# RMS factor applied to results, output projection from f32r halves, and feature-major state-space products in a two-block float32 kernel

## The chip, the cores and the metric

The kernel runs on one core of a Trainium2 chip. The metric is the device time of one execution in microseconds (us), lower is better. Of the engines, PE is TensorE (matrix products), DVE VectorE, ACT ScalarE, POOL GpSimd, and SP SyncE, which issues most transfers.

## What is computed

Two transformer blocks, one after the other, on 1,024 tokens of width 1,024, all in float32. The first is a hybrid mixer (latent attention, gated delta rule, pooling) and a mixture of experts. Its mixer ends in `y @ w_out`, 1024x1024 by 1024x1024. The second block, cut to what the change touches:

```python
rms(x, g)  = x * rsqrt(mean(x*x, -1) + eps) * g
swiglu     = (silu(x @ w_gate) * (x @ w_up)) @ w_down      # 1024 -> 2816 -> 1024
h = h + 0.5 * swiglu(rms(h, ffn1_norm), ...)
u = rms(h, mix_norm);  z = u @ w_in                        # q, k, v, s_in, gates
y_ssm = s5_branch(s_in)                                    # 512 columns, 2 directions
h = h + (g_attn * y_attn + g_ssm * y_ssm) @ w_out
h = h + 0.5 * swiglu(rms(h, ffn2_norm), ...)
h = h + (p @ ple_w_proj) * sigmoid(rms(h, ple_norm) @ ple_w_gate)
return rms(h, final_norm)
```

`s5_branch` is a linear recurrence with 64 complex states for each of 32 groups of 16 columns, forward and backward in time.

## The kernel before

The program is a row of stages (class `Stage`). Each is one block with a program for every engine; semaphores order the engines inside it, and at its end all engines meet at a barrier, so that no stage issues a transfer before the last one is over. Activations are feature-major: `hT[:, k]` is the k-th of 8 tiles of 128 features by 1,024 tokens.

A large product is made in one of two ways. In float32 it is one matmul for each 128x128 weight tile and 512 tokens. In "halves" each operand is split into an f32r value (`high`) and the f32r remainder (`low`), and three f32r matmuls (high·high, high·low, low·high) take the place of one in f32. `in_both_types` gives the same memory a float32 and an f32r name; so `hh` ("hT_halves") lies on `hT`, and `ul` ("uT_halves") on `uT`.

The places that the change touches:

- `stage_mix_out` (L1147): the output projection of the first block. One 4 MB transfer brings `w_out`; then 8 token tiles of 16 f32 matmuls (L1173), whose results DVE gates and adds.
- `stage_rms_features` (L1657): ACT squares the 8 feature tiles, PE sums each over the features with a matrix of ones (16 matmuls, L1705), DVE and ACT make the factor r (a square root and a reciprocal, L1713), and DVE multiplies every tile by gain and r (L1717). Where `halves` is given, ACT casts each result (L1691) and POOL subtracts (L1698). Where `keep` is given, `hT` is first stored to DRAM (`h_keep`, 4 MB), as `hh` will lie over it. Called five times: rms1, rms3, rms4 with halves (ahead of ffn1, ffn2, ple), rms2 and rms5 without.
- `stage_split_linear` (L1831): weight tiles of 128 columns come by SP, POOL splits them (L1870, L1872), PE makes the products (L1902, L1903, L1906). 22 tiles in each feed-forward input stage, 8 in ple.
- `stage_ssm` (L2521): in 4 rounds ("quarters") of 128 columns. PE makes `s_in` token-major by 64 f32 matmuls of 128x128 (L2604); DVE meanwhile makes the products of powers (L2722 to L2750), then waits for PE's states. A quarter's DVE work begins when the quarter before is over.

## Time and profile before

| | us |
|---|---|
| median of 3 runs | 5019.47 (5018.53 to 5020.19) |
| the profiled execution | 5018.97 |
| its span in the trace | 5017.2 |
| PE busy | 3986.3 (79%) |
| DVE, POOL, ACT busy | 1364.1, 961.8, 804.6 |

The mean granted clock of PE is 0.897. Times in rows are microseconds from the start of the span. An f32 matmul leaves two records and an f32r matmul one, so that the rows count 2 for each f32 matmul (x256 in L1173 are 128). A matmul's time in a row includes some of its pipeline, so the pace of matmuls is read from their starts. DVE and ACT start an operation of a row when the one before is out or its semaphore comes; what ended an idle time stands in brackets.

### The profile page before, as it was taken

The page shows a single profiled execution, that of the slowest core. Times are in us where ns is not written, and L with a number is a line of the kernel's source. Part 1 is how long each engine was busy: PE and PEld are TensorE (multiplying, and loading weights), DVE is VectorE, ACT ScalarE, POOL GpSimd, SP SyncE. Part 2 cuts the span into 40 slices and gives each one's busy share as a digit, 9 for nine tenths or more (in the row PEclk, how much of TensorE's full clock was granted, in tenths as well). Part 3 has the DMA queues.
Part 4 walks back from the last instruction along what each step waited for, and adds up shares of the span by engine and source line. Part 5 has one row for each costly group of instructions (what it writes and reads, how often), then busy time and mean ns, then how long its engine had stood idle before and what let it go on. Part 6 is the DMA issues. An engine that isn't in the chain of part 4 may idle for free. (4 is left out here: it accounts for less than half of the span.)

```text
span 5017.2 us, 46939 instructions
## 1 busy us (share of the span) xinstructions
PE 3986.3 (79%) x17440; PEld 2937.6 (59%) x17440; DVE 1364.1 (27%) x2709; ACT 804.6 (16%) x1181; POOL 961.8 (19%) x563
## 2 busy tenths in 40 slices
PE   7796888744998279998934674999897699989957
PEld 3444777324444168887723562777665488877735
DVE  0124555251111610001247563223111200012222
ACT  0113333110111300001110111223000100001121
POOL 0001232011110143323303001010212332323231
PEclk9897999875999589999967887999998899999978
DMA  6115000112998211112111001010211211121111
GB/s 241 45 28 215 13 9 1 72 50 57 363 364 310 93 43 49 50 42 75 46 51 29 10 10 43 25 37 11 51 40 61 67 42 50 42 75 46 38 35 49
DMA packets 352547, 373.36 MB, mean 74 GB/s; under 512 B 63269, under 2 KB 291892, under 8 KB 351668
## 3 DMA queue, kind: packets, MB, share of 16 engines
q1 hardware_dynamic: 336998, 315.48, 19.8%
q0 software_dynamic: 9792, 35.55, 2.0%
q10 hardware_dynamic: 5648, 20.97, 1.0%
q8 instruction: 56, 0.92, 0.1%
q14 instruction: 53, 0.43, 0.0%
HBM read 304.63 MB, written 64.97 MB: 74 GB/s over the span
## 5 line engine op out<-in xcount | busy, mean ns | idle before, releaser
L1902 PE MATMUL ffn_in_acc<-hT_halves,ffn_in_w_high 128*128 128x512 f32 x1408 | 550.0, 391 | 100.2 <-POOL ffn_in_w_halves L1872 100.2
L1903 PE MATMUL ffn_in_acc<-uT_halves,ffn_in_w_high 128*128 128x512 f32 x1408 | 549.8, 390 | 0.0
L1906 PE MATMUL ffn_in_acc<-hT_halves,ffn_in_w_halves 128*128 128x512 f32 x1408 | 434.9, 390 | 0.0
L1902 PEld LDWEIGHTS ffn_in_acc<-hT_halves,ffn_in_w_high 128*128 128x128 f32 x1408 | 265.5, 189 | 157.0 <-POOL ffn_in_w_halves L1872 101.9
L1949 DVE TENSOR_TENSOR aT<-aT,ffn_in_acc 128x1024 f32 x44 | 53.7, 1221 | 955.8 <-ACT aT L1946 955.8
L2039 PE MATMUL ffn_out_acc<-uT_halves,ffn_out_w_high 128*128 128x512 f32 x704 | 278.7, 396 | 40.7 <-POOL ffn_out_w_halves L1994 26.1
L1903 PEld LDWEIGHTS ffn_in_acc<-uT_halves,ffn_in_w_high 128*128 128x128 f32 x1408 | 265.5, 189 | 55.1
L1906 PEld LDWEIGHTS ffn_in_acc<-hT_halves,ffn_in_w_halves 128*128 128x128 f32 x1408 | 265.2, 188 | 55.2
L2040 PE MATMUL ffn_out_acc<-uT_halves,ffn_out_w_high 128*128 128x512 f32 x704 | 278.0, 395 | 0.0
L1505 PE MATMUL moe_gu<-moe_w_gate_up,moe_xT 128*128 128x512 f32 x512 | 227.0, 597 | 2.3 <-ACT moe_xT L1548 2.3
L2043 PE MATMUL ffn_out_acc<-uT_halves,ffn_out_w_halves 128*128 128x512 f32 x704 | 220.0, 394 | 0.0
L1870 POOL CAST ffn_in_w_high<-ffn_in_w 128x2048 fp32r<-128x2048 f32 x44 | 83.4, 1895 | 639.7 <-DMA ffn_in_w<-in_ffn_w_up_dram 639.7
L2604 PE MATMUL ssm_X<-ssm_w,uT 128*128 128x128 f32 x512 | 123.5, 408 | 100.3 <-DMA ssm_w<-in_w_in_dram 96.8
L1872 POOL TENSOR_TENSOR ffn_in_w_halves<-ffn_in_w,ffn_in_w_high 128x2048 fp32r<-128x2048 f32 x44 | 202.2, 4596 | 3.5
L2009 DVE TENSOR_TENSOR uT_halves<-aT,uT_halves 128x2048 fp32r<-128x2048 f32 x44 | 107.2, 2444 | 339.8 <-ACT uT_halves L2002 339.8
L2604 PEld LDWEIGHTS ssm_X<-ssm_w,uT 128*128 128x128 f32 x512 | 122.7, 336 | 101.3 <-issue 97.2
L2039 PEld LDWEIGHTS ffn_out_acc<-uT_halves,ffn_out_w_high 128*128 128x128 f32 x704 | 134.7, 191 | 70.6 <-POOL ffn_out_w_halves L1994 26.9
L1505 PEld LDWEIGHTS moe_gu<-moe_w_gate_up,moe_xT 128*128 128x128 f32 x512 | 98.0, 192 | 125.4 <-issue 124.1
L2040 PEld LDWEIGHTS ffn_out_acc<-uT_halves,ffn_out_w_high 128*128 128x128 f32 x704 | 134.7, 191 | 28.1
L2043 PEld LDWEIGHTS ffn_out_acc<-uT_halves,ffn_out_w_halves 128*128 128x128 f32 x704 | 134.5, 191 | 28.4
L2002 ACT CAST uT_halves<-aT 128x2048 fp32r (+1 forms) x44 | 83.8, 1908 | 404.9 <-PE ffn_out_acc L2043 400.2
L309 PE MATMUL proj_feat<-v,proj_w_features 128*128 128x512 f32 x256 | 113.0, 600 | 18.0 <-DMA proj_w_features<-in_w_in_dram 18.0
(585 smaller groups left out, 6914.1 us busy)
## 6 DMA issues: line engine op xcount, KB each, us to landing
moe_w_gate_up<-in_moe_w_gate_dram SPq DMA_DIRECT2D x32, 1024.0 KB, 7.6
moe_w_gate_up<-in_moe_w_up_dram SPq DMA_DIRECT2D x32, 1024.0 KB, 12.6
moe_w_down<-in_moe_w_down_dram SPq DMA_DIRECT2D x32, 1024.0 KB, 11.2
mod_w<-in_w_mod_dram SPq DMA_DIRECT2D x12, 2048.0 KB, 8.6
y_rows<-squares SPq DMA_DIRECT2D x6, 4096.0 KB, 34.2
ffn_in_w<-in_ffn_w_gate_dram SPq DMA_DIRECT2D x44, 512.0 KB
ffn_in_w<-in_ffn_w_up_dram SPq DMA_DIRECT2D x44, 512.0 KB
ffn_out_w<-in_ffn_w_down_dram SPq DMA_DIRECT2D x44, 512.0 KB
```

What stands on the lines that cost most here:

```text
L309: mm = pe.matmul(feat[:, half], wf[:, j % 2, k], hT[:, k, half * NW:(half + 1) * NW], start=(k == 0), stop=(k == KT - 1))
L1505: mm = pe.matmul(gu[:, j], xT[:, j, k], wgu[:, j, k], start=(k == 0), stop=(k == KT - 1))
L1872: pool.tensor_tensor(wl[:, j, 0:kh], w[:, j, 0:kh], wh[:, j], ALU.subtract).then_inc(w_ready, 1)
L1902: pe.matmul(acc[:, b, q, cols], wh[:, j, k], high[:, kk, cols], start=(k == k0), stop=False)
L1903: pe.matmul(acc[:, b, q, cols], wh[:, j, k], low[0][:, kk, cols], start=False, stop=False)
L1906: mm = pe.matmul(acc[:, b, q, cols], wl[:, j, k], high[:, kk, cols], start=False, stop=(k == k0 + kg - 1))
L2002: act.copy(ah[j], pair(aT, u)).then_inc(a_high, 1)
L2009: dve.tensor_tensor(al[j], pair(aT, u), ah[j], ALU.subtract).then_inc(a_ready, 1)
L2039: pe.matmul(acc[:, q, cols], wh[:, j, f, o], ah[j][:, f, cols], start=first and f == 0, stop=False, skip_group_check=True)
L2040: pe.matmul(acc[:, q, cols], wh[:, j, f, o], al[j][:, f, cols], start=False, stop=False, skip_group_check=True)
L2043: mm = pe.matmul(acc[:, q, cols], wl[:, j, f, o], ah[j][:, f, cols], start=False, stop=False, skip_group_check=True)
L2604: mm = pe.matmul(X[0][:, j * P:(j + 1) * P], uT[:, k].rearrange("p (c j) -> p j c", j=L)[:, j], w[:, k], start=(k == 0), stop=(k == KT - 1 ...
```

## The change

It has four parts. The output projection of the first block is made from halves. The stages rms1, rms3 and rms4 are joined with the linear stages behind them (`stage_normed_linear`): the products take `h * gain`, and r multiplies the results. The remaining `stage_rms_features` sum the squares on DVE. `stage_ssm` makes `s_in` feature-major with 512-wide matmuls, turns it with transposes, and makes its power products in wider DVE operations. In both of the last-named stages the loops of the hardware (`Fori`) become straight code.

PE, from the first RMS stage into the feed-forward input stage, before (rms and ffn_in are the two stages' names):

```order
L1705 MATMUL rms_acc<-rms_sq,squares 128x512 x16
L51 UNCONDITIONAL_BRANCH
L1874 UNCONDITIONAL_BRANCH
L1878 UNCONDITIONAL_BRANCH
L1878 ISA
L1885 REGISTER_ALU
L1902 MATMUL ffn_in_acc<-hT_halves,ffn_in_w_high 128x512
L1903 MATMUL ffn_in_acc<-uT_halves,ffn_in_w_high 128x512
```

PE now, first at the beginning of the joined stage, then between its weight tiles 0 and 1:

```order
L156 MATMUL hT_turned<-squares,v 128x128 x64
L51 UNCONDITIONAL_BRANCH
L2003 UNCONDITIONAL_BRANCH
L2027 MATMUL ffn_in_acc<-uT_halves,ffn_in_w_high 128x512
L2028 MATMUL ffn_in_acc<-hT_halves,ffn_in_w_high 128x512
L2027 MATMUL ffn_in_acc<-uT_halves,ffn_in_w_high 128x512
L2028 MATMUL ffn_in_acc<-hT_halves,ffn_in_w_high 128x512
L2031 MATMUL ffn_in_acc<-uT_halves,ffn_in_w_halves 128x512 x2
```

```order
L2028 MATMUL ffn_in_acc<-hT_halves,ffn_in_w_high 128x512
L2027 MATMUL ffn_in_acc<-uT_halves,ffn_in_w_high 128x512
L2028 MATMUL ffn_in_acc<-hT_halves,ffn_in_w_high 128x512
L2031 MATMUL ffn_in_acc<-uT_halves,ffn_in_w_halves 128x512 x2
L2039 MATMUL ffn_in_acc<-ffn_in_total,squares 128x512 x2
L2027 MATMUL ffn_in_acc<-uT_halves,ffn_in_w_high 128x512
```

The 16 summing matmuls have gone from the way in, and 2 come behind the first weight tile; `uT_halves` now holds the high part and `hT_halves` the low one. Ahead of each group of six in tile 0's first half stands a wait.

SP at the same place, before (h_keep is the store of hT, ffn_in_w the weight tile):

```order
L1673 DMA rms_gain<-in_ffn_norm_dram 128x8x1
L1675 DMA h_keep<-hT 128x8192
L51 UNCONDITIONAL_BRANCH
L1851 UNCONDITIONAL_BRANCH
L1853 UNCONDITIONAL_BRANCH
L1853 ISA
L1861 ISA
L1861 DMA ffn_in_w<-in_ffn_w_gate_dram 128x8x128
L1861 DMA ffn_in_w<-in_ffn_w_up_dram 128x8x128
```

SP now:

```order
L1971 DMA ffn_in_gain<-in_ffn_norm_dram 128x8x1
L1978 DMA ffn_in_w<-in_ffn_w_gate_dram 128x8x128
L1978 DMA ffn_in_w<-in_ffn_w_up_dram 128x8x128
L1984 DMA h_keep<-hT 128x1024 x8
L1978 DMA ffn_in_w<-in_ffn_w_gate_dram 128x8x128
L1978 DMA ffn_in_w<-in_ffn_w_up_dram 128x8x128
```

The first weight tile is issued ahead of the store, which is cut in eight, and the second behind it.

PE at the state-space stage, a quarter's beginning, before:

```order
L51 UNCONDITIONAL_BRANCH
L2593 UNCONDITIONAL_BRANCH
L2598 UNCONDITIONAL_BRANCH
L2598 ISA
L2600 REGISTER_ALU
L2604 MATMUL ssm_X<-ssm_w,uT 128x128 x64
L2610 MATMUL ssm_X<-squares,ssm_S 128x128
```

PE now (ssm_Yb is the buffer that holds the copied feature-major result):

```order
L51 UNCONDITIONAL_BRANCH
L2746 UNCONDITIONAL_BRANCH
L2756 MATMUL ssm_X<-uT,ssm_w 128x512 x16
L2760 MATMUL ssm_X<-squares,ssm_Yb 128x128 x8
L2765 MATMUL ssm_X<-squares,ssm_S 128x128
L2766 MATMUL ssm_X<-squares,ssm_S 128x128
```

64 matmuls have become 16 of four times the width, and 8 transposes stand ahead of the rows that follow.

The diff, cut to its core:

```diff
--- before.py
+++ after.py

-def stage_mix_out(nc, I, yT, mod_gate, v, nmean, ss):
+def stage_mix_out(nc, I, yT, y_low, mod_gate, v, nmean, ss):

     with Stage(nc, "mixout") as s:
-        w = s.sb("w", [P, KT, D])
+        (w, wl), wh = s.both("w", [P, KT, D]), s.sb("w_high", [P, KT, D], F32R)
+        yh = s.sb("y_high", [P, KT, SEQ], F32R)
...
-            pe.wait_ge(w_in, 16)
             for t in range(TT):
                 if t >= 2:
                     pe.wait_ge(acc_free, t - 1)
-                for c in range(2):
-                    for k in range(KT):
-                        mm = pe.matmul(acc[:, t % 2, c * NW:(c + 1) * NW], yT[:, k, t * P:(t + 1) * P],
-                                       w[:, k, c * NW:(c + 1) * NW], start=(k == 0), stop=(k == KT - 1))
+                for k in range(KT):
+                    if t == 0:
+                        pe.wait_ge(w_low, k + 1)
+                        pe.wait_ge(y_down, k + 1)
+                    rows = slice(t * P, (t + 1) * P)
+                    for a, ws in ((yh, (wh, wl)), (y_low, (wh,))):
+                        for m in ws:
+                            for c in range(2):
+                                cols = slice(c * NW, (c + 1) * NW)
+                                mm = pe.matmul(acc[:, t % 2, cols], a[:, k, rows], m[:, k, cols], start=(k == 0 and a is yh and m is wh),
+                                               stop=(k == KT - 1 and a is y_low))
                 mm.then_inc(acc_ready, 1)

         @block.vector
         def _(dve):
+            for k in range(KT):
+                dve.wait_ge(w_high, k + 1)
+                dve.tensor_tensor(wl[:, k], w[:, k], wh[:, k], ALU.subtract).then_inc(w_low, 1)
+                dve.wait_ge(y_high, k + 1)
+                dve.tensor_tensor(y_low[:, k], yT[:, k], yh[:, k], ALU.subtract).then_inc(y_down, 1)
...
+            for k in range(KT):
+                act.copy(yh[:, k], yT[:, k]).then_inc(y_high, 1)
+                act.wait_ge(w_in[k], 16)
+                act.copy(wh[:, k], w[:, k]).then_inc(w_high, 1)
             moments(act, v, v_ready, sm, sum_ready, nmean, mean_ready, junk, chain, ss)
...
-def stage_rms_features(nc, name, hT, gain, ones, uT, keep=None, halves=None):
+def stage_rms_features(nc, name, hT, gain, ones, uT, keep=None):
...
-            if halves is not None:
-                if keep is not None:
-                    act.wait_ge(kept, 16)
-                for k in range(KT):
-                    act.wait_ge(done, k + 1)
-                    act.copy(halves[0][:, k], uT[:, k]).then_inc(up, 1)
-
-        @block.gpsimd
-        def _(pool):
-            if halves is not None:
-                for k in range(KT):
-                    pool.wait_ge(up, k + 1)
-                    pool.tensor_tensor(halves[1][:, k], uT[:, k], halves[0][:, k], ALU.subtract).then_inc(down, 1)

         @block.tensor
         def _(pe):
-            for k in range(KT):
-                pe.wait_ge(sq_ready, k + 1)
-                for c in range(2):
-                    mm = pe.matmul(acc[:, c * NW:(c + 1) * NW], ones, sq[:, k % 2, c * NW:(c + 1) * NW], start=(k == 0), stop=(k == KT - 1))
-                mm.then_inc(sq_used, 1)
+            pe.wait_ge(sq_used, KT)
+            for c in range(2):
+                mm = pe.matmul(acc[:, c * NW:(c + 1) * NW], ones, total[:, c * NW:(c + 1) * NW], start=True, stop=True)
+            mm.then_inc(var_ps, 1)

         @block.vector
         def _(dve):
-            dve.wait_ge(sq_used, KT)
+            for k in range(KT):
+                dve.wait_ge(sq_ready, k + 1)
+                if k == 0:
+                    dve.tensor_copy(total[:], sq[:, 0]).then_inc(sq_used, 1)
+                else:
+                    dve.wait_ge(sq_used, k)
+                    dve.tensor_tensor(total[:], total[:], sq[:, k % 2], ALU.add).then_inc(sq_used, 1)
+            dve.wait_ge(var_ps, 1)
             dve.tensor_scalar(r[:], acc[:], 1.0 / D, RMS_EPS, ALU.mult, ALU.add).then_inc(var_ready, 1)
...
+def stage_normed_linear(nc, name, hT, gain, ones, hi, lo, groups, tiles, act_part, dve_part, keep=None):
...
+        (w, wl), wh = s.both("w", [P, 2, kt, P]), s.sb("w_high", [P, 2, kh, P], F32R)
...
+            load(0)
+            if keep is not None:
+                for k in range(KT):
+                    sp.dma_start(keep[:, k], hT[:, k]).then_inc(kept[k], 16)
+            load(1)
...
+                pe.wait_ge(w_ready, m + 1)
+                k0 = 0
+                for q, group in enumerate(groups):
+                    if m == 1 and q == 1:
+                        pe.wait_ge(var_ready, 1)
...
+                            if m == 0 and q == 0:
+                                pe.wait_ge(down, kk + 1)
+                            for c in range(2):
+                                cols = slice(c * NW, (c + 1) * NW)
+                                pe.matmul(acc[:, j, q, cols], wh[:, j, k], high[:, kk, cols], start=(k == k0), stop=False)
+                                pe.matmul(acc[:, j, q, cols], wh[:, j, k], low[0][:, kk, cols], start=False, stop=False)
+                            for c in range(2):
+                                cols = slice(c * NW, (c + 1) * NW)
+                                mm = pe.matmul(acc[:, j, q, cols], wl[:, j, k], high[:, kk, cols], start=False, stop=(k == k0 + kg - 1))
...
+                mm.then_inc(acc_ready, 1)
+                if m == 0:
+                    pe.wait_ge(sq_used, KT)
+                    for c in range(2):
+                        cols = slice(c * NW, (c + 1) * NW)
+                        mm = pe.matmul(acc[:, 1, 1, cols], ones, total[:, cols], start=True, stop=True)
+                    mm.then_inc(var_ps, 1)
...
+                act.activation(hi[:, k], hT[:, k], ACT.Copy, scale=g[:, k:k + 1]).then_inc(up, 1)
+                if k >= 2:
+                    act.wait_ge(sq_used, k - 1)
+                act.activation(sq[:, k % 2], hT[:, k], ACT.Square).then_inc(sq_ready, 1)
...
+            dve.wait_ge(gin, 16)
+            for k in range(KT):
+                dve.wait_ge(sq_ready, k + 1)
+                if keep is not None:
+                    dve.wait_ge(kept[k], 16)
+                dve.scalar_tensor_tensor(out=lo[:, k], in0=hT[:, k], scalar=g[:, k:k + 1], in1=hi[:, k],
+                                         op0=ALU.mult, op1=ALU.subtract).then_inc(down, 1)
+                if k == 0:
+                    dve.tensor_copy(total[:], sq[:, 0]).then_inc(sq_used, 1)
+                else:
+                    dve.wait_ge(sq_used, k)
...
+            dve.wait_ge(r_ready, 1)
+            for m in range(tiles):
+                dve.wait_ge(acc_ready, m + 1)
+                dve.tensor_tensor(t[:, 0], acc[:, m % 2, 0], r[:], ALU.mult).then_inc(scaled, 1)
+                dve_part(dve, m, acc[:, m % 2, 1], t, r, act_ready, acc_free, chain)
...
+    def silu_gate(act, m, t):
+        return act.activation(aT[:, m], t[:, 0], ACT.Silu)
+
+    def times_up(dve, m, up, t, r, act_ready, acc_free, chain):
+        dve.tensor_tensor(t[:, 1], up, r[:], ALU.mult).then_inc(acc_free, 1)
+        dve.wait_ge(acc_free, m + 1)
+        dve.wait_ge(act_ready, m + 1)
+        dve.tensor_tensor(aT[:, m], aT[:, m], t[:, 1], ALU.mult).then_inc(chain, 1)
+        dve.wait_ge(chain, m + 1)
+
+    stage_normed_linear(nc, name + "_in", hT, gain, ones, ul, hh, [[(rows(wg), ul, hh)], [(rows(wu), ul, hh)]], FT,
+                        silu_gate, times_up, keep=h_keep)
+    low = ul
...
+            for n in range(L + 1):
+                st(dve.tensor_copy(falling[:, :, L - n], powers[:, :, n]))
...
+        sT = Yb[:].rearrange("p (j c) -> p j c", j=L)
...
+            sp.dma_start(w[:, 0], win[:, :, 3 * NW:3 * NW + P]).then_inc(w_in[0], 16)
...
-            pe.sem_inc(m["s2_ps"], 1)
             pe.wait_ge(m["zeroed"], 1)
-            with pe.Fori(0, Q) as i:
-                pe.wait_ge(m["w_in"], i * 16 + 16)
+            for i in range(Q):
+                pe.wait_ge(w_in[i % 2], 16 * (i // 2 + 1))
                 pe.wait_ge(m["q_done"], i + 1)
+                for c in range(2):
+                    cols = slice(c * NW, (c + 1) * NW)
+                    for k in range(KT):
+                        mm = pe.matmul(X[0][:, cols], w[:, i % 2, k], uT[:, k, cols], start=(k == 0), stop=(k == KT - 1))
+                mm.then_inc(m["f_ps"], 1)
+                pe.wait_ge(m["f_sb"], i + 1)
                 for j in range(L):
-                    for k in range(KT):
-
-                        mm = pe.matmul(X[0][:, j * P:(j + 1) * P], uT[:, k].rearrange("p (c j) -> p j c", j=L)[:, j], w[:, k],
-                                       start=(k == 0), stop=(k == KT - 1), skip_group_check=True)
+                    mm = pe.transpose(X[0][:, j * P:(j + 1) * P], sT[:, j], ident)
...
+                act.copy(sT, X[0][:, :].rearrange("p (c j) -> p j c", j=L)).then_inc(m["f_sb"], 1)
...
-                        t1, t2 = pt1[:, :, l], pt2[:, :, l]
-                        dve.tensor_tensor(t1, b4(0), wide(0), ALU.mult)
-                        ins = dve.tensor_tensor(t2, b4(1), wide(1), ALU.mult)
-                    st(ins)
...
+                    each = lambda x, n: x.unsqueeze(2).broadcast_to([P, PQ, n, SI])
+                    over = lambda c, table, first, n: table[:, c, first:first + n, at:at + PQ].rearrange("p n q -> p q n").unsqueeze(3).broadcast_to([P, PQ, n, SI])
+                    into = lambda c: over(c, (falling, powers)[d], (1, 0)[d], L)
+                    outof = lambda c: over(c, (powers, falling)[d], 0, L + 1)
+                    if i:
+                        dve.wait_ge(m["min_ps"], i * 2)
+                        dve.wait_ge(m["yb_ps"], i)
+                    dve.tensor_tensor(pt1[:, :, 0:L], each(b4(0), L), into(0), ALU.mult)
+                    st(dve.tensor_tensor(pt2[:, :, 0:L], each(b4(1), L), into(1), ALU.mult))
...
-                dve.wait_ge(m["q_done"], i + 2)
...
-            stage_rms_features(nc, "rms1", hT, W("ffn1_norm"), ones, uT, keep=h_keep, halves=(hh, ul))
-            stage_ffn(nc, "ffn1", W("ffn1_w_gate"), W("ffn1_w_up"), W("ffn1_w_down"), ul, aT, hT, hh, h_keep)
+            stage_ffn(nc, "ffn1", W("ffn1_norm"), W("ffn1_w_gate"), W("ffn1_w_up"), W("ffn1_w_down"), ones, hT, hh, ul, aT, h_keep)
```

## Rows read from the trace of the kernel before

**Rows 1.** The page's first part: engine, busy us, share of the span, instructions.
```profile
PE 3986.3 (79%) x17440; PEld 2937.6 (59%) x17440; DVE 1364.1 (27%) x2709; ACT 804.6 (16%) x1181; POOL 961.8 (19%) x563
```

**Rows 2.** Timeline around the first block's output projection: start us, us, engine, line, operation.
```profile
922.74 0.37 SPq L1161 DMA_DIRECT2D mixout_w<-in_w_out_dram  x1
...
935.39 113.18 PE L1173 MATMUL mixout_acc<-mixout_w,hT 128*128 128x512 f32 x256 [14.05 <-DMA mixout_w<-in_w_out_dram]
```

**Rows 3.** Timeline inside the first feed-forward stage, PE, one weight tile apart.
```profile
1800.31 0.39 PE L1902 MATMUL ffn_in_acc<-hT_halves,ffn_in_w_high 128*128 128x512 f32 x1
...
1801.67 0.39 PE L1902 MATMUL ffn_in_acc<-hT_halves,ffn_in_w_high 128*128 128x512 f32 x1
```

**Rows 4.** Stretches: us, busy PE, PEld, DVE, ACT, POOL, then granted clock, DMA share, GB/s.
```profile
935.00:941.00 6.00, 5.61 (x7) 2.51 (x8) 0.00 (x0) 0.00 (x0) 0.00 (x0) 0.50 1.03 422
2695.00:2700.00 5.00, 4.54 (x19) 4.55 (x20) 4.65 (x30) 0.00 (x0) 1.67 (x4) 0.56 0.08 17
```

**Rows 5.** Timeline from the first RMS stage to the first feed-forward matmul.
```profile
1721.99 2.00 ACT L1683 ACTIVATE rms_sq<-hT 128x1024 f32<-128x1024 f32 x2 [1.24 <-PEq L53]
...
1741.18 6.55 DVE L1713 RECIPROCAL rms_rms<-rms_rms 128x1024 f32<-128x1024 f32 x1 [1.12 <-ACT rms_rms L1685]
1747.77 20.10 DVE L1717 SCALAR_TENSOR_TENSOR uT<-hT,rms_gain,rms_rms 128x1024 f32<-128x1024 f32 x8
...
1750.28 24.39 POOL L1698 TENSOR_TENSOR uT_halves<-uT,hT_halves 128x1024 fp32r<-128x1024 f32 x8 [85.92 <-ACT hT_halves L1691]
...
1775.75 0.40 SPq L1861 DMA_DIRECT2D ffn_in_w<-in_ffn_w_gate_dram  x1
...
1783.01 1.89 POOL L1870 CAST ffn_in_w_high<-ffn_in_w 128x2048 fp32r<-128x2048 f32 x1 [8.34 <-DMA ffn_in_w<-in_ffn_w_up_dram]
...
1789.53 0.79 PE L1902 MATMUL ffn_in_acc<-hT_halves,ffn_in_w_high 128*128 128x512 f32 x1 [50.74 <-POOL ffn_in_w_halves L1872]
```

**Rows 6.** One line's instructions, by name: ns min/median/max, first and last start us.
```profile
L1717 DVE SCALAR_TENSOR_TENSOR uT<-hT,rms_gain,rms_rms x40: 1276/1282/3368, 1747.8 to 4998.0; 128x1024 f32<-128x1024 f32 x40
```

**Rows 7.** Waits of the SP queue: us in total, times, longest us.
```profile
SPq L51 <- DMA h_keep<-hT: 36.3, 3, 12.7
```

**Rows 8.** DMA issues: KB each, median us to landing.
```profile
proj_conv_w<-in_gdn_conv_dram SPq DMA_DIRECT2D x4, 3.0 KB, 6.1
```

**Rows 9.** Timeline from the fourth RMS stage to the ple stage's first matmul.
```profile
4779.18 2.00 ACT L1683 ACTIVATE rms_sq<-hT 128x1024 f32<-128x1024 f32 x2 [1.65 <-PEq L53]
...
4841.09 0.29 PEld L1902 LDWEIGHTS ple_acc<-uh,ple_w_high 128*128 128x128 f32 x1 [45.93 <-POOL ple_w_halves L1872]
```

**Rows 10.** Timeline of the second RMS stage's variance sum.
```profile
2543.14 17.01 PE L1705 MATMUL rms_acc<-rms_sq,squares 128*128 128x512 f32 x32 [6.52 <-ACT rms_sq L1683]
```

**Rows 11.** Groups by line, state-space stage: busy us, mean ns | idle before, releaser.
```profile
L2604 PE MATMUL ssm_X<-ssm_w,uT 128*128 128x128 f32 x512 | 123.5, 408 | 100.3 <-DMA ssm_w<-in_w_in_dram 96.8 <-ACT yS L2701 3.6
...
L2740 DVE TENSOR_TENSOR ssm_pt<-ct,powers 128x64 f32 x144 | 32.1, 223 | 1.3
...
L2710 DVE TENSOR_TENSOR ssm_pt<-ssm_X,hT 128x512 f32<-128x512 f32 x32 | 22.1, 692 | 62.3 <-PE ssm_X L2641 60.6
...
L2619 PE MATMUL ssm_X<-squares,ssm_A 128*128 128x128 f32 x64 | 8.5, 276 | 0.0
...
L2701 ACT COPY yS<-ssm_X 128x1024 f32 x4 | 4.0, 1012 | 8.9 <-PE ssm_X L2671 8.9
```

**Rows 12.** Timeline of the state-space stage's first quarter and the next one's start.
```profile
2693.62 0.54 DVE L2715 COPY ssm_Bq<-bbar 128x64 f32 x2 [7.88 <-POOL ssm_pad L2580]
...
2695.46 0.84 PE L2604 MATMUL ssm_X<-ssm_w,uT 128*128 128x128 f32 x2 [96.75 <-DMA ssm_w<-in_w_in_dram]
...
2727.43 0.06 DVE L2757 MEMSET ssm_R<- 128x4 f32 x1
...
2738.63 1.53 DVE L2710 TENSOR_TENSOR ssm_pt<-ssm_X,hT 128x512 f32<-128x512 f32 x2 [11.14 <-PE ssm_X L2641]
...
2785.28 4.84 PEld L2604 LDWEIGHTS ssm_X<-ssm_w,uT 128*128 128x128 f32 x20 [1.39 <-ACT yS L2701]
```

More of the change, by code:

```diff
@@ L2677, in _ @@
             act.sem_inc(m["q_done"], 1)
-            with act.Fori(0, Q) as i:
-                act.wait_ge(m["s2_ps"], i + 2)
+            for i in range(Q):
+                act.wait_ge(m["f_ps"], i + 1)
+                act.copy(sT, X[0][:, :].rearrange("p (c j) -> p j c", j=L)).then_inc(m["f_sb"], 1)
+                act.wait_ge(m["s2_ps"], i + 1)
                 for g in range(G8):
@@ L2704, in _ @@
         def _(dve):
-            N = 100
+            st = Steps(dve, m["chain"])
             dve.wait_ge(m["d_in"], 16 * L)
             dve.wait_ge(m["zeroed"], 1)
-            with dve.Fori(0, Q) as i:
-                st = Steps(dve, m["chain"], at=i * N)
+            for i in range(Q):
                 op = lambda o, a, b, f: st(dve.tensor_tensor(o, a, b, f))
@@ L2743, in _ @@
+                        st(dve.tensor_tensor(pt2[:], each(c4(1), L + 1), outof(1 - part), ALU.mult))
                         for g in range(2):
@@ L2983, in second_block @@
             aT = b.enter_context(nc.sbuf_tensor("aT2", [P, FT, SEQ], F32))
[L2984 to L2985 removed]
+            stage_ffn(nc, "ffn2", W("ffn2_norm"), W("ffn2_w_gate"), W("ffn2_w_up"), W("ffn2_w_down"), ones, hT, hh, ul, aT, h_keep)
         with ExitStack() as b:
```

179 lines of the change are left out of this document (119 added, 60 removed).

## The prediction

> **What bounds the kernel.** I read the page's first part, then the timelines around the five places that the diff touches. PE is busy for 3986 of 5017 us [rows 1], and the program is a row of stages with barriers between them. So each part of the change is worth what it takes from its own stage, and the parts add up. Three kinds of time are to be seen.
>
> First, f32 products. The 128 matmuls of the output projection take 113.18 us, 0.88 us each, behind a transfer that PE awaits from 922.74 to 935.39 [rows 2]. Six f32r matmuls of the same width take 1.36 us (1801.67 less 1800.31), 0.227 each [rows 3]. Three of them replace one: 0.68 us for 0.88.
>
> Second, the ways into the normed linear stages. From the first square at 1721.99 to the first feed-forward matmul at 1789.53 PE has nothing but the sum of squares; there pass one behind another the reciprocal (6.55), eight products of DVE against which POOL works (20.10 and 24.39), the barrier, a weight tile's transfer (1775.75 to 1783.01) and its halving (1783.01 to 1789.5) [rows 5]. That is 67.5 us. Ahead of ple it is 61.9 [rows 9].
>
> Third, the state-space stage: a quarter takes 89.8 us (2695.46 to 2785.28) [rows 12], and its 64 narrow f32 matmuls run for 123.5 us in four quarters, 30.9 each [rows 11].
>
> **Output projection.** The weight's first 512 KB land about 926.5: 4 MB take 12.65 us, and at 422 GB/s [rows 2, 4] a piece takes 1.24, which leaves 2.7 of latency. ACT casts (about 1.0 for 128x1024, from the squares in [rows 5]), and DVE makes two subtractions for each k. Alone, a 128x1024 operation of two inputs takes 1.28 us [rows 6], so 2.56 a step, slower than the pieces arrive: 927.5 + 8 x 2.56 = 948.0. The last step's six matmuls bring tile 0 to 950. Seven tiles of 48 at 0.227 are 76.3: 1026.3, and I add 0.7 since PE comes out of a paced tile, not at full clock; a stretch that begins like this one was granted 0.50 [rows 4]. Before, the stage's matmuls ended at 935.39 + 113.18 = 1048.6. **21.6 us** gained; 17 if PE stays longer at half clock, 24 if DVE's operations overlap as well as they can.
>
> **Way into ffn1.** The first weight tile is issued at the stage's start: 1722.2 + 7.3 [rows 5] = 1729.5, halves at 1735.9. ACT needs the gain (a transfer of 4-byte pieces; between 1 and 6.1 us, the slowest small one I found [rows 8]; I take 4), then a cast and a square: 1728.4. DVE needs the first eighth of the store as well, 1.24 behind the weights: 1730.8. (The whole store took 12.1 us on average [rows 7]; in eighths it moves as fast as DVE goes on, 2.56 each.) DVE then makes the low half and the running sum, 16 operations, of which the last low half ends 7 x 2.56 + 1.28 = 19.2 later. POOL halves two weight tiles in this time, 2 x 6.4. Where DVE met POOL an operation took up to 3.37 instead of 1.28 [rows 6]. Fully in each other's way that adds up to 11 us, with the luckiest interleaving 4; I take 6.5: 1756.5. Then the last group of six at a low clock: the first half-tile is through at 1758.8. At full speed it takes 48 x 0.227 = 10.9, so it is as if the stage's products had begun at 1747.9. Before they began at 1789.53, at half clock, which costs 2.2 (the first matmul pair of such a stretch runs at 0.50 [rows 4]): 1791.7. Gained 43.8. Against it stand two f32 matmuls for the variance behind tile 0 (1.7) and, at the stage's end, one more operation of DVE before ACT (1.3): **40.8**, between 34 and 50.
>
> Is the factor r ready in time? The sum ends about 1758; but PE makes the variance only behind tile 0, at 1771.4. Then 1.3, a root of 1.3, the reciprocal 6.55: 1780.9. DVE frees the first accumulator 2.6 later, 1783.5, and PE asks for it behind tile 1, at 1793. No wait. In the 22 tiles after that DVE does three operations where it did one, 3.9 of 21.8 us.
>
> **ffn2 and ple.** The way into ffn2 took 66.3 by the same timeline, and its weight tile 1.2 us less to land: **39.6**. For ple nothing waits for a store. DVE begins with gain, cast and square at 4786; 19.2 and 4 for POOL's smaller tiles: 4809; half-tile through at 4811, as if begun at 4800.1, against 4841.09 + 2.2 [rows 9]: 43.2, less 3.0: **40.2**, between 33 and 46. Here r is ready at 4822.6 and the accumulator free at 4827, just when PE asks (4827.5): no wait, but no room either.
>
> **rms2 and rms5.** PE's sum took 17.0 us [rows 10]. Eight additions at 1.28 behind the first square and two f32 matmuls at half clock (3.4) take 13.7. **3 us each**, 1 to 4.
>
> **State-space stage.** 16 f32 matmuls of 512 columns at 0.85 are 13.7, with 1.3 for a clock that is below full at a quarter's start; then ACT's copy 1.01 and eight transposes, 1.1 by their like [rows 11]. So 17.1 for 30.9: 13.8 in each of three quarters, 41.4. In the first the clock costs 1.0 more, and the weights are issued earlier: PE began at 2695.46 but could at 2693.3, when POOL's zeros are there (DVE starts behind them at 2693.62 [rows 12]): 14.9. Does DVE follow? Its first part ran to 2727.43. Sixteen to eighteen small operations at 0.135 become two of 512 or 576 columns, and such a one takes 0.69 [rows 11]: 2.6 becomes 1.45, eight times, so it ends at 2718.5. PE's states came at 2738.63 [rows 12], 12.2 behind the old S2 copy; now 2723.6. DVE is ahead by 5. From the second quarter on it starts before the old quarter is out. Against it: nine more copies in the parameter stage (2.0), and the rest of a quarter, whose PE work had its clock raised by 31 us of steady matmuls and now by 15; I take 1 us a quarter, 4. **50.3**, between 38 and 60.
>
> **Sum.** 21.6 + 40.8 + 39.6 + 40.2 + 6 + 50.3 = 198.5. The profiled execution took 5018.97 (its span 5017.2; the median of the runs is 5019.47, half a microsecond off): **4820.5 us**. All low ends together give 4863, all high ones 4781.
>
> **Rivals.** *One, DVE cannot make the halves beside POOL.* If every one of the 16 operations took 3.37 [rows 6], a way in would have 53.9 for 20.5, less the 6.5 allowed above: 27 lost in each of three, 4820.5 + 81 = 4902. For it: the old row, where all of DVE's eight products met POOL and took 20.10 instead of 10.2 [rows 5]. Against it: POOL is there busy for 24.39 us, now for 12.8, and its old work on these halves is gone. 6%.
> This is where a rule of the Trainium skill speaks ("SBUF — State Buffer", section "Who interferes with whom"): a DVE instruction with two inputs in SBUF contends with a GpSimd one that reads SBUF, over a shared port pair held by whoever came first for the whole instruction. The trace is near to it: 3.37 at most against 1.28. By it the price ends when POOL's instruction ends, so that it allows the 11 us above, not 32.
>
> *Two, the clock in the state-space stage.* Of the 58.9 us of a quarter beside L2604 about half may be PE's, in short bursts. If all of it went at half clock where it now has mostly full, that is 14 us a quarter with half of it already slow, 56 in all, and the stage would be 6 us slower than before: 4877. For it: the clock was 0.56 at its beginning [rows 4]. Against: wide f32 matmuls keep PE as busy as narrow ones. 7%.
>
> *Three, slower: straight code.* 4,992 f32r matmuls (2 x 22 x 96, 8 x 48, 384) are now written out. If PE's instructions came too slowly, each would cost more; from 198.5 / 4992 = 40 ns more (267 instead of 227) the kernel is slower than before; at 300 ns it would take 5185. For it: PE works through one every 0.227 us, and each has a weight load beside it. Against: the loop body of before is itself a straight run of 192 matmuls at full pace [rows 3], and the 128 of the output projection stand without a gap in their row [rows 2]. 4%.
> The Trainium skill ("Runtime: NRT & Kernel Launch", section "Instruction fetch mechanics") has instructions fetched in sequence ahead of the engine, mostly hidden, and stalls at taken branches; by that rule the loops were the dearer form, and this rival falls.
>
> *Four, the joined stage does not start early*, because the store or the gain is late by 10 us or more, so that DVE's chain starts at 1741 and 4796: 30 us are lost, 4850. The eighths of the store share their queues with two weight tiles. 6%.
>
> **Chances.** Forecast with its own range (4785 to 4860) 77%, the rivals 6, 7, 4 and 6. The range of 8 in 10 reaches a little past my bounds on the slow side: 4787 to 4866. A change of 0.2% (10 us) is what a measurement of this kernel tells from none. Only rival three ends above that: slower 3%, within 1%, faster 96%.
>
> **What would show it.** In the profile after: the output projection's last matmul about 91 us behind its first; the first feed-forward matmul within 20 us of the stage's beginning, in eight paced steps, and its tile 0 complete about 48 us behind it (91 before); DVE's pairs of low half and sum at 2.56 with a few operations of 3.4 where POOL's halving lies; one matmul each 0.227 in the 22 tiles, without gaps; quarters of 75 to 77 us instead of 89.8. It is wrong if DVE's 16 operations take over 40 us, if PE waits for r at tile 2, if the pace of the written-out matmuls is over 0.24, or if the quarters stay above 84.

## The result, and the profile of the changed kernel

The changed kernel takes 4807.88 us (median of 4 runs, 4806.78 to 4810.43) where the kernel before, beside it, takes 5019.0: a ratio of 0.9581, with 95% interval 0.9567 to 0.9596. It is 211 us faster; 198.5 were forecast, and the time lies 12.6 us under the 4820.5 of the forecast, inside its range. The profiled execution took 4810.43 us with a span of 4808.8, 208.4 less than the span before.

Two lines of the page answer to [rows 1]; the second is the feed-forward product (busy us, mean ns of one, then what PE waited for).

```profile
PE 3843.8 (80%) x17076; PEld 2838.9 (59%) x17076; DVE 1502.9 (31%) x2390; ACT 786.8 (16%) x1171; POOL 894.4 (19%) x539
L2027 PE MATMUL ffn_in_acc<-uT_halves,ffn_in_w_high 128*128 128x512 f32 x1408 | 553.7, 393 | 45.1 <-POOL ffn_in_w_halves L2001 31.4
```

PE's busy time fell by 142.5 us, its idle time by 66. The first product's mean is 393 ns (391 before), and the starts of DVE's scaling of two neighbouring tiles (L2077, 1794.06 and 1815.82) lie 21.76 us apart, twice 48 matmuls at 0.227. So the straight code runs at the pace that the loop had.

The lengths of the stages, each from the end of the stage ahead of it to the end of its own last instruction, in us of the span:

| stages | before | after | gained | forecast |
|---|---|---|---|---|
| output projection | 132.90 | 109.94 | 23.0 | 21.6 |
| ffn1, with its RMS | 820.00 | 778.99 | 41.0 | 40.8 |
| rms2 | 37.51 | 34.45 | 3.1 | 3 |
| state-space parameters | 61.16 | 63.16 | -2.0 | -2.0 |
| state-space stage | 369.37 | 308.23 | 61.1 | 52.3 |
| ffn2, with its RMS | 817.28 | 779.58 | 37.7 | 39.6 |
| ple, with its RMS | 183.75 | 140.15 | 43.6 | 40.2 |
| rms5 | 37.06 | 34.73 | 2.3 | 3 |
| all others | 2558.17 | 2559.52 | -1.4 | 0 |

**The output projection**, the timeline of its paced first tile; it answers to [rows 2].

```profile
926.68 1.04 ACT L1213 CAST mixout_w_high<-mixout_w 128x1024 fp32r<-128x1024 f32 x1 [2.57 <-DMA mixout_w<-in_w_out_dram]
930.26 1.19 PE L1183 MATMUL mixout_acc<-mixout_w_high,mixout_y_high 128*128 128x512 f32 x2 [8.62 <-DVE hT_halves L1193]
...
944.79 1.22 DVE L1193 TENSOR_TENSOR hT_halves<-hT,mixout_y_high 128x1024 fp32r<-128x1024 f32 x1
947.91 1.22 DVE L1197 SCALAR_TENSOR_TENSOR mixout_tmp<-mixout_gate,mixout_acc 128x1024 f32<-128x1024 f32 x1 [1.90 <-PE mixout_acc L1183]
```

The first piece of the weight is there at 926.68, as worked out. DVE's 16 subtractions run from 927.75 to 946.01 at 1.14 us each, not 1.28: an operation of 1.22 or 1.28 in a row shares its last tenth with the next. Tile 0's result is with DVE at 947.91, where I had 950. The last tile's is there at 1025.95: seven tiles took 78.0 us and not 77.0, as a matmul took 0.2325 us here (11.16 us a tile) and not the 0.227 of the feed-forward stage.

**The way into ffn1**, the timeline of ACT, POOL, DVE and of PE's first matmul; it answers to [rows 5].

```profile
1702.97 1.15 ACT L2046 ACTIVATE uT_halves<-hT,ffn_in_gain 128x1024 fp32r<-128x1024 f32 x1 [3.69 <-DMA ffn_in_gain<-in_ffn_norm_dram]
...
1707.05 1.89 POOL L1999 CAST ffn_in_w_high<-ffn_in_w 128x2048 fp32r<-128x2048 f32 x1 [64.08 <-DMA ffn_in_w<-in_ffn_w_up_dram]
1708.38 1.63 DVE L2063 SCALAR_TENSOR_TENSOR hT_halves<-hT,ffn_in_gain,uT_halves 128x1024 fp32r<-128x1024 f32 x1 [8.58 <-DMA h_keep<-hT]
1709.03 5.34 POOL L2001 TENSOR_TENSOR ffn_in_w_halves<-ffn_in_w,ffn_in_w_high 128x2048 fp32r<-128x2048 f32 x1
1709.94 4.98 DVE L2066 COPY ffn_in_total<-ffn_in_sq 128x1024 f32<-128x1024 f32 x1
1714.42 0.80 PE L2027 MATMUL ffn_in_acc<-uT_halves,ffn_in_w_high 128*128 128x512 f32 x1 [15.35 <-POOL ffn_in_w_halves L2001]
1714.84 1.27 DVE L2063 SCALAR_TENSOR_TENSOR hT_halves<-hT,ffn_in_gain,uT_halves 128x1024 fp32r<-128x1024 f32 x1
...
1720.88 2.78 POOL L1999 CAST ffn_in_w_high<-ffn_in_w 128x2048 fp32r<-128x2048 f32 x1 [6.51 <-DMA ffn_in_w<-in_ffn_w_up_dram]
1721.84 2.91 DVE L2063 SCALAR_TENSOR_TENSOR hT_halves<-hT,ffn_in_gain,uT_halves 128x1024 fp32r<-128x1024 f32 x1
1723.75 5.39 POOL L2001 TENSOR_TENSOR ffn_in_w_halves<-ffn_in_w,ffn_in_w_high 128x2048 fp32r<-128x2048 f32 x1
1724.67 5.55 DVE L2069 TENSOR_TENSOR ffn_in_total<-ffn_in_total,ffn_in_sq 128x1024 f32<-128x1024 f32 x1
...
1734.81 1.27 DVE L2063 SCALAR_TENSOR_TENSOR hT_halves<-hT,ffn_in_gain,uT_halves 128x1024 fp32r<-128x1024 f32 x1
...
1748.51 1.88 PE L2039 MATMUL ffn_in_acc<-ffn_in_total,squares 128*128 128x512 f32 x4
```

Read DVE's lines against POOL's. The copy that opens the running sum starts at 1709.94, inside POOL's subtraction, and ends 0.55 us behind it (1714.92 against 1714.37): 4.98 us for an operation that takes 0.69 when POOL is idle (shown below). The addition of 1724.67 does the same with the second tile's subtraction: 5.55 for 1.21, and it ends 1.08 behind POOL (1730.22 against 1729.14). Beside them stand the two products that meet POOL (1.63 and 2.91). Undisturbed, a pair takes 2.33. The eighth low half ends at 1736.08, 27.7 us behind the first one's start; seven pairs and one operation at their own pace would be 17.1 (the first pair, which holds the copy, takes 1.80 without POOL, in `l_one_store` below). So POOL costs DVE 10.6 us here, against the 6.5 that I took and the 11 that I gave as the most. PE has its first weights from 1714.42 on, and the tile is over at 1748.51.

**A quarter of the state-space stage**, the timeline of the second one's start; it answers to [rows 12].

```profile
2705.63 13.97 PE L2756 MATMUL ssm_X<-uT,ssm_w 128*128 128x512 f32 x32 [1.19 <-ACT yS L2858]
...
2719.64 1.01 ACT L2835 COPY ssm_Yb<-ssm_X 128x1024 f32<-128x1024 f32 x1 [14.15 <-PE ssm_X L2756]
2720.71 1.09 PE L2760 MATMUL ssm_X<-squares,ssm_Yb 128*128 128x128 f32 x8 [1.10 <-ACT ssm_Yb L2835]
2721.84 1.45 ACT L2838 COPY ssm_S<-ssm_X 128x128 f32<-128x128 f32 x8 [1.18 <-PE ssm_X L2760]
```

The copy into S2 begins 16.2 us into the quarter where it began 30.9 into it. In the next rows, windows of a quarter's first part and of its rest, before and after (the columns are those of [rows 4]).

```profile
2785.30:2816.20 30.90, 30.84 (x128) 30.65 (x128) 24.92 (x136) 1.25 (x2) 0.00 (x0) 0.94 0.00 1
2816.20:2874.30 58.10, 33.62 (x212) 24.66 (x212) 30.84 (x64) 12.10 (x26) 0.00 (x0) 0.82 0.10 19
```

```profile
2705.60:2721.80 16.20, 15.06 (x40) 6.85 (x40) 12.74 (x27) 1.01 (x1) 0.00 (x0) 1.00 0.01 2
2721.80:2780.40 58.60, 34.58 (x212) 25.32 (x212) 34.52 (x53) 10.80 (x24) 0.00 (x0) 0.83 0.10 19
```

The wide matmuls have the full clock, the narrow ones had 0.94; the rest of the quarter has 0.83 where it had 0.82. The rest of the quarter is 0.5 us longer than before (58.6 for 58.1), where I had charged 1 us to a lower clock.

### The profile page after: what moved, and what is told of

Its sections match the earlier page's. It is cut to its first block and busy times, and to the rows that moved or that the text cites. A ratio compares the mean times of both kernels' runs of the same rounds, so it can differ in the third digit from the quotient of the medians.

```text
span 4808.8 us, 44411 instructions
## 1 busy us (share of the span) xinstructions
PE 3843.8 (80%) x17076; PEld 2838.9 (59%) x17076; DVE 1502.9 (31%) x2390; ACT 786.8 (16%) x1171; POOL 894.4 (19%) x539
## 5 line engine op out<-in xcount | busy, mean ns | idle before, releaser
L2031 PE MATMUL ffn_in_acc<-uT_halves,ffn_in_w_halves 128*128 128x512 f32 x1408 | 436.2, 391 | 0.0
L2031 PEld LDWEIGHTS ffn_in_acc<-uT_halves,ffn_in_w_halves 128*128 128x128 f32 x1408 | 266.4, 189 | 55.8
L2077 DVE TENSOR_TENSOR ffn_in_sq<-ffn_in_acc,ffn_in_rms 128x1024 f32<-128x1024 f32 x44 | 53.9, 1224 | 743.2 <-PE ffn_in_acc L2031 743.1
L2086 ACT ACTIVATE aT<-ffn_in_sq 128x1024 f32<-128x1024 f32 x44 | 46.7, 1062 | 864.8 <-DVE ffn_in_sq L2077 864.8
L2756 PE MATMUL ssm_X<-uT,ssm_w 128*128 128x512 f32 x128 | 57.6, 609 | 100.5 <-POOL ssm_pad L2733 96.9
L309 PE MATMUL proj_feat<-v,proj_w_features 128*128 128x512 f32 x256 | 113.5, 602 | 18.2 <-DMA proj_w_features<-in_w_in_dram 18.2
```

What stands on the lines that cost most here:

```text
L309: mm = pe.matmul(feat[:, half], wf[:, j % 2, k], hT[:, k, half * NW:(half + 1) * NW], start=(k == 0), stop=(k == KT - 1))
L2031: mm = pe.matmul(acc[:, j, q, cols], wl[:, j, k], high[:, kk, cols], start=False, stop=(k == k0 + kg - 1))
```

## The experiments

All are compared with the kernel before, on the same chip and in the same rounds. Lengths of single stages are read from their traces as in the table above. The changed kernel did not run in these rounds, and the rounds used three chips; so "less than the changed kernel" rests on the ratios and, more finely, on the lengths of the stages.

**The parts one by one.** Three kernels hold one part each of the change, the rest as before: `p_mixout` the new `stage_mix_out`, `p_linear` the joined linear stages, `p_ssm` the new `stage_ssm` and `falling` table.

> The kernel before with the output projection from halves alone. Theory (stages add up, each part is worth what its stage lost): the stage ends 23 us earlier, 5019 becomes 4996, and every later stage keeps its length within 1 us. Rival (the parts gain from each other, by code that is fetched or by a clock carried over a barrier): the gain is under 18 or over 28 us, and later stages differ from those of the kernel before.

> The kernel before with the three joined normed linear stages alone (rms2 and rms5 as before). Theory: 41 + 38 + 43 = 122 us are gained, 4897. Rival: some of the 38 to 43 us of a stage is owed to the other parts, and the three together bring under 112.

> The kernel before with the state-space change alone. Theory: 61 us in the stage, 2 us given back in the parameter stage, 59 in all: 4960. My prediction's sizes (13.8 us a quarter and 1 us a quarter lost again to the clock) would give 50: 4969.

| kernel | median us | ratio (95%) | stages that it changes: gained, us |
|---|---|---|---|
| p_mixout | 4992.59 | 0.9947 (0.9931 to 0.9964) | projection 23.0 |
| p_linear | 4901.35 | 0.9771 (0.9755 to 0.9787) | ffn1 41.0, ffn2 37.8, ple 42.9 |
| p_ssm | 4953.91 | 0.9874 (0.9857 to 0.9890) | parameters -2.0, stage 60.5 |

The parts do not lean on each other: each stage gains alone what it gains in the whole. By their stages the three bring 203 us, and with the 5.4 of the sums on DVE in rms2 and rms5 (which no kernel holds alone) that is the 208.4 of the span, but for 0.2. Their medians, beside 5014.85 us of the kernel before in the same rounds, say 22.3, 113.5 and 60.9, which is 197. Stages that are not touched show what one profile can tell: ffn1 took 816.9 in `p_mixout` where the kernel before shows 820.0, and the state-space stage 373.0 where it shows 369.4. So the "within 1 us" that I had expected of the later stages of `p_mixout` did not hold. Whether the new projection has a part in these two differences single profiles cannot tell; the state-space stage is as long in `p_linear` (372.8), and ffn1 is 819.8 in `p_ssm`, neither of which touches it. The medians of `p_linear` alone (about 107 to 123 us by its interval) would not rule out its rival of under 112; its stages, 121.7, do. For `p_ssm` the interval, about 55 to 72 us, leaves out the 50 of the prediction's sizes.

**What the state-space gain is made of.** `s_narrow_pe` is the changed kernel with PE's old matmuls:

```diff
-                for c in range(2):
-                    for k in range(KT):
-                        mm = pe.matmul(X[0][:, cols], w[:, i % 2, k], uT[:, k, cols], ...)
-                ... copy to sT, 8 transposes
+                for j in range(L):
+                    for k in range(KT):
+                        mm = pe.matmul(X[0][:, j * P:(j + 1) * P], uT[:, k]...[:, j], w[:, i % 2, k], ...)
```

> The changed kernel with the 64 narrow f32 matmuls a quarter in place of the 16 wide ones, the copy and the transposes; DVE's wide products and its early start stay. Theory (PE's projection is what set a quarter): each quarter is 14 to 14.7 us longer, 89 again, 4808 + 57 = 4865. Rival (a good part of the gain is DVE's, which no longer waits for the end of a quarter): quarters of about 80 us, 4830.

4866.45 us, 0.9700 (0.9684 to 0.9716); the stage takes 366.2, its quarters 89.1, 88.8, 91.7 and 89.0. Of the 61.1 us gained 58.0 have gone; of the 3.2 that are left 2.1 are the earlier start. So DVE's edits alone bring next to nothing, and it is PE's projection that sets a quarter. Whether it can set one without DVE's edits is another question. Three more kernels take DVE's part in turn: `s_narrow_dve` has the 16 or 18 small operations again, `s_late_dve` the wait for the end of a quarter, `s_narrow_late` both.

```diff
                     if i:
-                        dve.wait_ge(m["min_ps"], i * 2)
-                        dve.wait_ge(m["yb_ps"], i)
+                        dve.wait_ge(m["q_done"], i + 1)
```

> The changed kernel with DVE's power products in the narrow operations of 128x64; DVE still starts the next quarter's products early. Theory (early start alone hides them): only the first quarter, where there is no earlier one to start in, is longer, by about 6 us (DVE starts 2.2 behind PE and needs 33.9, where the states are there at 30.1); the others keep 75: 4808 + 6 = 4814. Rival (the width is what lets DVE keep up): 4 quarters each 6 us or more longer, 4832 or more.

> The changed kernel with DVE's narrow products and with its wait for the end of the quarter. Theory: DVE becomes the bound of every quarter; its first part ends 37.5 into the quarter where the states are there at 28.4, so 9 us more in three quarters and 6 in the first: 4808 + 33 = 4841. Rival (PE's projection bounds all the same): within 5 us of 4808.

> The changed kernel with DVE's wide products, but with its wait for the end of a quarter. It closes the square: early and wide 308 us in the stage, early and narrow 312, late and narrow 322. Theory (DVE's first part takes 24 us wide and 31 narrow, and PE's states come at 28): hidden without the early start too, the stage stays within 2 us of 308, 4808. Rival (the early start itself is needed): 3 us a quarter more, 4818.

| state-space stage, us | wide products | narrow products |
|---|---|---|
| DVE starts early | 308.2 (the changed kernel) | 311.6 |
| DVE waits for the quarter's end | 307.9 | 321.6 |

The kernels took 4813.34 (0.9592, 0.9576 to 0.9608), 4824.77 (0.9613, 0.9597 to 0.9629) and 4810.15 us (0.9589, 0.9574 to 0.9604). So 13.4 of the 61.1 us need one of DVE's two edits beside PE's. The wide products alone hide DVE's work. The early start alone does so in every quarter but the first, where the narrow products cost 4.4 us; the others keep 74.1 to 74.9. Without both, 13.4 us were lost, where I expected 33. I had taken from the kernel before that DVE's first part ends 37.5 us into a quarter. There its first operation came 3.2 us behind the end of the quarter ahead (2785.23 for the second quarter), at the turn of the hardware loop: DVE waited for the end of a quarter at the bottom of the loop, so that the turn lay behind the wait. PE and ACT wait behind their turns, and PE's first matmul came at 2785.28. DVE's first operation of the second quarter, in the kernel before and in `s_narrow_late`, whose quarter began at 2707.70:

```profile
2788.44 0.53 DVE L2715 COPY ssm_Bq<-bbar 128x64 f32 x2 [15.44 <-issue]
```

```profile
2707.66 0.23 DVE L2883 TENSOR_TENSOR ssm_pt<-ssm_Bq,powers 128x64 f32<-128x64 f32 x1 [10.87 <-ACT yS L2858]
```

In straight code, with the wait for the same event, it comes at once; the two copies of 0.7 us stand ahead of the wait, and the operations themselves take 2 us less (31.9 for 33.9 in the first quarter). No run changes the loop alone. So the part ends at 31.3, 3.0 behind PE's states at 28.4: three quarters at 2.5 to 3.4 us and the first at 4.3 are the 13.4.

**The meeting of DVE and POOL.** `l_hold` adds one wait: POOL begins the second tile when all low halves are made.

```diff
+                if m == 1:
+                    pool.wait_ge(down, KT)
```

> The changed kernel with POOL's halving of the second weight tile held back until DVE has made all low halves. Theory (DVE and POOL block each other for whole operations, 1.6 and 4.3 us lost in the ffn1 way by the second tile): low halves are ready 5.9 us earlier in both feed-forward stages and about 3 in ple, PE has its second tile in time all the same: 4808 - 14 = 4794. Rival (the two only share bandwidth, the loss comes back elsewhere, or the second tile becomes late): within 3 us of 4808, or slower.

4793.63 us, 0.9552 (0.9537 to 0.9568), 14 us less than the changed kernel, as expected. The two intervals touch (0.9568 and 0.9567); the stages settle it. Its rows of the second tile:

```profile
1725.54 1.27 DVE L2065 SCALAR_TENSOR_TENSOR hT_halves<-hT,ffn_in_gain,uT_halves 128x1024 fp32r<-128x1024 f32 x1
1726.74 1.21 DVE L2071 TENSOR_TENSOR ffn_in_total<-ffn_in_total,ffn_in_sq 128x1024 f32<-128x1024 f32 x1
1726.95 2.76 POOL L2001 CAST ffn_in_w_high<-ffn_in_w 128x2048 fp32r<-128x2048 f32 x1 [15.87 <-DVE hT_halves L2065]
1729.79 4.60 POOL L2003 TENSOR_TENSOR ffn_in_w_halves<-ffn_in_w,ffn_in_w_high 128x2048 fp32r<-128x2048 f32 x1
```

The additions are all of 1.21 us now. The first tile of ffn1 is over 6.1 us earlier in the stage, as the 5.9 that DVE had lost to the second tile would have it. The stage as a whole is 7.7 us shorter, ffn2 6.7, ple 3.0, in all 17.4; the 1.6 us that are left in ffn1 I can't place, and they are within what an untouched ffn1 differed by.

Here a rule of the Trainium skill can be weighed ("SBUF — State Buffer", section "Who interferes with whom"): DVE and GpSimd share a port pair, under an exclusive lock for the whole instruction, which two-input DVE operations need when GpSimd reads SBUF, and copies when they run in a two-port mode. The trace agrees: the copy and the addition end 0.55 and 1.08 us behind POOL's subtraction, about the time that each takes alone (0.69 and 1.21), as if they had begun when it was over. The low half of 1721.84 ends 1.09 behind POOL's cast in the same way. POOL is held up too: that cast, which began inside DVE's addition of 1720.70, took 2.78 us where the first tile's took 1.89. So a price per meeting is what is left of POOL's instruction, not a factor on DVE's own.

**The order of DVE's work.** `l_lows_first` gives the squares eight buffers (in the feed-forward stages the last eight tiles of `aT`, which are written much later). DVE then makes eight low halves, and the sum behind them. The copy that opened the sum is gone, and ACT no longer waits for DVE.

```diff
-                act.activation(sq[:, k % 2], hT[:, k], ACT.Square).then_inc(sq_ready, 1)
+                act.activation(squares[:, k], hT[:, k], ACT.Square).then_inc(sq_ready, 1)
...
             for k in range(KT):
                 dve.wait_ge(sq_ready, k + 1)
                 ... the low half
+            for k in range(1, KT):
+                ... dve.tensor_tensor(total[:], total[:] if k > 1 else squares[:, 0], squares[:, k], ALU.add)
```

> The changed kernel with eight buffers for the squares, so that DVE makes the eight low halves first and the running sum behind them. Theory (DVE's chain of 16 operations sets when tile 0 can be made): the last low half is there about 12 us earlier in each feed-forward stage and 6 in ple, and r is still in time: 4808 - 30 = 4778. Rival (r or the variance then ends last, or POOL's halving of tile 0 does): under 10 us gained.

4785.32 us, 0.9534 (0.9519 to 0.9550): 10.1, 10.3 and 3.6 us less in the three stages, 24.0 where I expected 30. DVE's two groups in its ffn1:

```profile
1706.62 15.93 DVE L2062 SCALAR_TENSOR_TENSOR hT_halves<-hT,ffn_in_gain,uT_halves 128x1024 fp32r<-128x1024 f32 x8 [9.65 <-DMA h_keep<-hT]
...
1722.48 5.63 DVE L2067 TENSOR_TENSOR ffn_in_total<-aT 128x1024 f32<-128x1024 f32 x1
```

The eight low halves take 15.93 us instead of 27.7. The sum now pays the meeting with POOL (5.63), where it has room in the feed-forward stages: PE asks for it only behind tile 0. The meeting with POOL's first tile stays with the low halves (the second takes 5.55 us). PE's only wait in ffn1 up to the end of tile 0, and the one that is new in ple:

```profile
PE ffn_in_acc L2028 <- POOL ffn_in_w_halves L2002: 16.5, 1, 16.5
```

```profile
PE ple_acc L2040 <- DVE ple_total L2067: 2.5, 1, 2.5
```

So the rival was right in its mechanisms, though not in its size: in the feed-forward stages POOL's halving of tile 0 is now what PE waits for, and in ple the sum is late by 2.5 us.

**The store in eighths.** `l_one_store` stores `hT` in one transfer, behind the first weight tile, and DVE waits for it once.

> The changed kernel with the store of hT as one transfer again, behind the first weight tile. Theory: DVE starts 6 to 7 us later in ffn1 and ffn2, but no longer meets POOL's first tile, which cost it 3.8 us; 2 to 4 us more in each, 4808 + 6 = 4814, and nothing in ple. Rival (the store in eighths is what makes the early start): 9 us more in each, 4826. Rival (the store is hidden either way): within 2 us of 4808.

4817.15 us, 0.9605 (0.9590 to 0.9619). ffn1 and ffn2 are 3.0 and 3.4 us longer, ple is the same, as expected. DVE's first three operations:

```profile
1714.92 1.28 DVE L2062 SCALAR_TENSOR_TENSOR hT_halves<-hT,ffn_in_gain,uT_halves 128x1024 fp32r<-128x1024 f32 x1 [17.31 <-DMA h_keep<-hT]
1716.12 0.69 DVE L2065 COPY ffn_in_total<-ffn_in_sq 128x1024 f32<-128x1024 f32 x1
1716.73 1.28 DVE L2062 SCALAR_TENSOR_TENSOR hT_halves<-hT,ffn_in_gain,uT_halves 128x1024 fp32r<-128x1024 f32 x1
```

It starts 17.3 us into the stage where it started 8.6 into it. That is 8.7 later, more than the 6 to 7 of my theory, but the copy takes 0.69 us for 4.98 and the first product 1.28 for 1.63, since POOL's first tile is over. So the store in eighths is worth 3 us a stage and not 9: what DVE gains by its earlier start it mostly spends waiting for POOL.

**A kernel that beats both.** `x_both` is `l_lows_first` with token tiles 0 and 1 of the output projection both made in the paced stretch, twelve matmuls for each k; `x_both_hold` adds the wait of `l_hold`.

```diff
+            for k in range(KT):
+                pe.wait_ge(w_low, k + 1)
+                pe.wait_ge(y_down, k + 1)
+                for t in range(2):
+                    mm = six(t, k)
+                    if k == KT - 1:
+                        mm.then_inc(acc_ready, 1)
```

> The kernel with eight square buffers, and in the output projection token tiles 0 and 1 both made in the stretch that DVE's subtractions pace. Theory: DVE paces each k at 2.28 us, PE's six matmuls fill 1.36 of it, twelve would take 2.72, so tile 1 costs 8 x 0.44 = 4 us instead of 10.9, less a little for the lower clock at the start: 5 to 7 us less than the 4785 of the kernel with the eight buffers alone, 4779. Rival (the first tile's result, later by 4 us, delays DVE and ACT behind it up to the stage's end): within 2 us of 4785.

> The same, and POOL's second weight tile held back until all low halves are made. Theory: what the second tile still costs the low halves is under 2 us a feed-forward stage, and the running sum behind them has slack of its own: 0 to 4 us less than without the hold, 4777. Rival (the held tile is late, and the blocked sum delays r): up to 10 us more.

`x_both` takes 4781.80 us, 0.9533 (0.9520 to 0.9546), the fastest here; its projection is 3.8 us shorter than in the changed kernel. That the whole is faster than `l_lows_first` is not shown, as the intervals overlap. The two tiles take 24.7 us from PE's first matmul, not 21.8: the first twelve matmuls took 5.07 us, in a stretch with a granted clock of 0.50, and each later twelve about 2.79 and not 2.72. That is the miss against 5 to 7. `x_both_hold` takes 4787.42 (0.9543, 0.9530 to 0.9556), 5.6 us more. ffn1 and ffn2 are the same as without the wait (768.2 and 769.2), ple is 5.1 longer. PE's waits in ple, in `x_both` and then with the wait:

```profile
PE ple_acc L2047 <- DVE ple_total L2074: 1.2, 1, 1.2
```

```profile
PE ple_acc L2049 <- DVE ple_total L2076: 4.9, 1, 4.9
```

The held second tile now lies on the running sum, and in ple the first tile is short, 14.3 us of matmuls: the sum is late. Behind PE's wait of 4.9 us the clock fell as well (the last figure but two; the same window of `x_both` shows 1.00):

```profile
4621.90:4628.50 6.60, 5.83 (x10) 3.28 (x11) 1.94 (x2) 0.75 (x1) 3.43 (x2) 0.50 0.00 0
```

The rival of that run was right, and the wait that helped by 14 us in one order of DVE's work costs 5.6 in the other.

## Why the prediction was right, and where it was not

The stages add up as forecast, and what was named as setting each of them is what sets it, apart from the steps below. The total came out 12.6 us better than forecast: mostly the state-space stage (8.8) and ple (3.4). Misses of several terms cancel in between, and where they do the closeness is luck.

- **Projection:** 21.6 forecast, 23.0 measured. The path came as worked out. DVE's pace of 1.14 for 1.28 brought tile 0 out 2.4 us earlier in the stage, and PE's 0.2325 for 0.227 gave 1.0 back. In the list of what would show it, "91 us from first to last matmul" was miscounted: 930.26 to 1025.9 is 96, and by my own steps it should have read 97.
- **ffn1:** 40.8, measured 41.0, by misses that cancel, which is luck. POOL cost 10.6 us and not 6.5, since a meeting lasts until POOL's operation ends; against it, DVE's operations by themselves take 17.1 and not 19.2, DVE started 0.9 us earlier than worked out, the last group of six took 1.6 behind the last low half and not 2.3, and the variance matmuls cost 1.3 for 1.7. Tile 0's first half was not made in eight paced steps: PE waited for DVE only twice, 2.3 and 4.2 us, at the meetings with POOL's second tile. That the first half-tile would be through just behind the last low half was right.
- **ffn2:** 39.6, measured 37.7. After the change the two feed-forward stages are alike (779.0 and 779.6); before, they were 820.0 and 817.3, and I had counted 1.2 of these 2.7 us. They are no property of ffn1: where it was untouched it took 816.9 and 819.8 in two other profiles.
- **ple:** 40.2, measured 43.6. ACT had the gain 2.8 us into the stage, so DVE began 5.1 into it and not 7.5. Its work up to the last low half took 23.0 us for 23.2, with POOL at 5.9 and not 4 and its own pace faster by 2.1; the last group and the variance took 0.8 less. The first accumulator was free in time: PE's only waits in the stage are for POOL's first tile and DVE's low halves.
- **rms2 and rms5:** 3.1 and 2.3 for 3 each; parameters 2.0 for 2.0.
- **State-space stage:** this is the term that was mis-sized most, 61.1 us for 52.3. I charged 1.3 us a quarter for a start below full clock and 1 us for a lower clock behind it. The windows show 1.00 in the first part and 0.83 (0.82 before) in the rest. The first part took 16.2 us and not 17.1, the rest lost 0.5 and not 1: about 14.2 us a quarter instead of 12.8. Another 2.7 were in the kernel before, by luck: its third quarter took 91.8 where the others took 89.0 to 89.8. A window of that quarter shows a granted clock of 0.69, and the one that answers to it in the second shows 1.00:

```profile
2906.70:2912.20 5.50, 5.49 (x34) 5.49 (x35) 4.52 (x23) 0.00 (x0) 0.00 (x0) 0.69 0.00 0
2817.70:2821.40 3.70, 3.70 (x33) 3.70 (x34) 3.60 (x18) 0.00 (x0) 0.00 (x0) 1.00 0.00 0
```

  It is PE's transposes of S2 that it falls on. Each kernel with the narrow matmuls has one or two such quarters (91.8 to 93.5 in `p_mixout`, 91.8 twice in `p_linear`, 91.7 in `s_narrow_pe`); with the wide ones on PE and DVE as in the change, the longest is 76.4. Why the clock fell just there stays open.
- **The rivals.** DVE was held up by POOL, in 4 of 16 operations, for 10.6 us in a feed-forward way and 5.9 in ple, not in all of them. The clock did not fall in the state-space stage, and the written-out feed-forward matmuls keep the pace of the loop. No transfer was late by anything near the 10 us of the fourth.
